# The first product of each inversion level in 64x64 tiles, with the off-diagonal corner zeroed by ScalarE

## What was changed

The first product of a level takes, for each chunk and head, one 64x64 block of a direction as its weights in place of two diagonal 32x32 blocks. The off-diagonal corner in that block must then be zero. ScalarE copies the corner to the slot `GZ` (`corner_taken`), waits for that copy, and writes zeros over the corner; the last product reads the corner from its copy. TensorE waits for both corners ahead of the first product. `GZ` is also the slot of the gated output of the pair before, so ScalarE waits for the store of that output and VectorE waits, before it writes it, until the last product has read the corner. One weave string of VectorE changes.

```diff
-WEAVE.update((("V", 1, t), "stssttsssttssssssssstssssssspspssssstsssstsptsssssspsppsppsssppspsssppsssssspssspspsp") for t in (KT,))
+WEAVE.update((("V", 1, t), "stssttsssttssssssssstssssssspspssssstsssstspsssstsspsppsppsssppspsssppsssssspssspspsp") for t in (KT,))
...
+        off, off_copied = event("corner_taken", 2), event("corner_copied", 2)
...
+        def corner(d):
+            q, a = ((0, H), (3, 0))[d]
+            held = arena[lanes(q), GZ * T:GZ * T + T].rearrange("p (h c n) -> p h c n", h=2, n=H)
+            return held, pblock(d, lanes(q))[:, :, :, a:a + H]
+
+        def corner_block(h, q):
+            return lambda c: arena[lanes(q), GZ * T + (h * NCH + c) * H:GZ * T + (h * NCH + c) * H + H]
+
+        def zero_corner(d):
+            q, col = ((0, C_MASK), (3, C_MASK + 3 * C - 1))[d]
+            return const[lanes(q), None, None, col:col + 1].to_broadcast([H, 2, NCH, H])
...
-                def a_block(h, q, col):
-                    return lambda c: pcols(q // 2, h, c, col * H, col * H + H, lanes(q))
+                def first_product(h):
+                    a = X_ * T + h * NCH * H
+                    for c in range(NCH):
+                        for d in DIRS:
+                            mm = mm64(bank(2 + h, side(d), c * H, c * H + H), pcols(d, h, c, 0, C, side(d)),
+                                      arena[side(d), a + c * H:a + c * H + H], True, True)
+                    mm.then_inc(tm.sem, 1)
...
                             if n == 1:
                                 pe.wait_ge(*pm.at(g, 4 + h))
-                            small(2 + h, four, [a_block(h, q, q % 2) for q in four], [d_block(X_, h, q) for q in four], tm)
+                                pe.wait_ge(*off.at(g, 1))
+                            first_product(h)
                             yield
...
-                        small(2 + h, late, [a_block(h, early[d], 1 - d) for d in DIRS], [d_block(X_, h, q) for q in early], tm)
+                        small(2 + h, late, [corner_block(h, early[d]) for d in DIRS], [d_block(X_, h, q) for q in early], tm)
...
+                    def corner_taken(d):
+                        held, own = corner(d)
+                        if g > 1:
+                            act.wait_ge(s_ya, 16 * (g - 1))
+                        act.activation(held, own, ACT.Copy).then_inc(off_copied.sem, 1)
+                        act.wait_ge(*off_copied.at(g, d))
+                        act.activation(own, zero_corner(d), ACT.Copy).then_inc(off.sem, 1)
+
                     act.wait_ge(*pm.at(g, 2))
                     for h in range(2):
                         for q in (0, 1):
+                            if (q, h) == (1, 1):
+                                corner_taken(0)
                             yield from gather(q, h)
                     act.wait_ge(*pm.at(g, 5))
                     for h in range(2):
                         for q in (2, 3):
+                            if (q, h) == (3, 1):
+                                corner_taken(1)
                             yield from gather(q, h)
...
                                 dve.wait_ge(s_ya, 16 * (g - 2))
+                            if j == 0 and t <= KT:
+                                dve.wait_ge(*tm.at(g - 1, 2 * NLEV + 1))
                             dve.tensor_tensor(slot(GZ, a, b), slot(PT0, a, b), landed("gu", j, j),
                                               ALU.mult).then_inc(ya.sem, 1 if l < DEPTH - 1 else 2)
```

## The program it belongs to

```python
def wkv_scan(S0, decay, k, v, kk, kka, r, reverse):
    def step(S, inp):
        w_t, k_t, v_t, kk_t, kka_t = inp[:5]
        sa = jnp.einsum('bhvk,bhk->bhv', S, kk_t)
        S = (S * w_t[:, :, None, :] - sa[..., None] * kka_t[:, :, None, :]
             + v_t[..., None] * k_t[:, :, None, :])
        y = jnp.einsum('bhvk,bhk->bhv', S, inp[5]) if want_y else None
        return S, y
...
for d, rev in enumerate((False, True)):
    s_ctx, yc = wkv_scan(s0, dec_c, kd_c, v_c, kk_c, kka_c, r_c, rev)
    _, yx = wkv_scan(s_ctx, dec_x, kd_x, v_x, kk_x, kka_x, r_x, rev)
```

## Where the time went without the edit

| | |
|---|---|
| median of 3 runs | 4062.14 us (4060.43 to 4069.28) |
| profiled execution | 4078.1 us, span 4076.3 us |
| TensorE matmuls | busy 3883.9 us (95% of the span), 51,352 instructions |
| VectorE | busy 1687.4 us (41%) |
| ScalarE | busy 1147.3 us (28%) |
| mean granted clock of TensorE | 0.984 |
| pair phases, about | 160 to 1010 us and 2340 to 3210 us |

### Profiler output for the unedited kernel

One profiled execution on the slowest core, in us unless ns is written; L12 is line 12 of the kernel. 1 busy time (PEld: TensorE's weight loads), 2 busy tenths in 40 slices (PEclk: granted clock), 3 DMA queues, 4 the chain that ended last, 5 costly groups with the idle time before them and its releaser, 6 DMA issues.

```text
span 4076.3 us, 111810 instructions
## 1 busy us (share of the span) xinstructions
PE 3883.9 (95%) x51352; PEld 2547.9 (63%) x51352; DVE 1687.4 (41%) x2721; ACT 1147.3 (28%) x2003; POOL 550.6 (14%) x436
## 2 busy tenths in 40 slices
PE   7999999999999999999999989999999999999998
PEld 3566666666555555655555556666666556678887
DVE  2555566654862111322231255555555422122232
ACT  3444444442122000200000344444444221021001
POOL 0000000000022221122232000000000023213443
PEclk8999999999999999999999999999999999999999
DMA  5000000000333222211112300000010253242224
GB/s 205 25 9 25 25 25 25 25 23 28 114 121 108 92 89 95 78 62 54 61 62 67 128 25 9 23 23 23 23 34 21 65 195 115 83 145 88 88 86 131
DMA packets 76337, 277.40 MB, mean 68 GB/s; under 512 B 8672, under 2 KB 13024, under 8 KB 75488
## 3 DMA queue, kind: packets, MB, share of 16 engines
q1 hardware_dynamic: 67968, 235.96, 18.1%
q10 hardware_dynamic: 6624, 29.04, 1.9%
q0 software_dynamic: 1280, 5.24, 0.3%
HBM read 256.58 MB, written 13.63 MB: 66 GB/s over the span
## 4 chain that ended last, share of the span: by engine, by line
PE 88%; DVE 5%; ACT 4%; issue 3%; DMA 1%; POOL 0%; ACTq 0%; DVEq 0%; SPq 0%; POOLq 0%
PE psum L1156 17%; PE psum L1670 16%; PE psum L1040 12%; PE psum L741 9%; PE psum L1467 9%; PE psum L1602 6%; PE psum L1052 5%; PE psum L1562 3%; DVE arena L2359 3%; PE psum L1625 2%; PE psum L1188 2%; PE psum L732 2%; PE psum L1000 2%; PE psum L1018 1%; DMA ring<-w_stream_in 1%
## 5 line engine op out<-in xcount | busy, mean ns | idle before, releaser
L1156 PEld LDWEIGHTS psum<-arena 32*32 32x32 f32 (+3 forms) x40512 | 696.3, 117 | 369.0 <-issue 296.0
L1156 PE MATMUL psum<-arena 32*32 32x32 f32 (+4 forms) x40512 | 789.4, 207 | 97.5 <-issue 65.7
L1040 PE MATMUL psum<-arena,ring 128*128 128x512 f32 (+1 forms) x1408 | 575.8, 526 | 2.8 <-ACT arena L1858 1.6
L741 PE MATMUL psum<-arena,ring 128*128 128x512 f32 (+1 forms) x1264 | 460.5, 522 | 3.8 <-DVE arena L2552 3.8
L741 PEld LDWEIGHTS psum<-arena,ring 128*128 128x128 f32 x1264 | 237.8, 190 | 228.7 <-issue 199.1
L1670 PE MATMUL psum<-arena 128*128 128x384 f32 (+1 forms) x1344 | 368.6, 432 | 0.0
L1040 PEld LDWEIGHTS psum<-arena,ring 128*128 128x128 f32 x1408 | 240.2, 191 | 144.2 <-issue 117.7
L1670 PEld LDWEIGHTS psum<-arena 128*128 128x128 f32 x1344 | 255.4, 190 | 106.4
L1670 PE MATMUL psum<-arena,ring 128*128 128x384 f32 (+1 forms) x1008 | 278.5, 432 | 0.0
L2991 POOL DMA_DIRECT2D ya_spill<-arena x16 | 8.8, 553 | 1989.7 <-DVE arena L2552 1989.7
L1670 PEld LDWEIGHTS psum<-arena,ring 128*128 128x128 f32 x1008 | 191.5, 190 | 79.6
(11 more groups left out here) (175 smaller groups left out, 4432.2 us busy)
## 6 DMA issues: line engine op xcount, KB each, us to landing
ring<-w_stream_in SPq DMA_DIRECT2D x440, 512.0 KB, 3.7
x_spill<-arena ACTq DMA_DIRECT2D x2, 3072.0 KB, 8.7
arena<-x_spill ACTq DMA_DIRECT2D x16, 384.0 KB, 6.4
arena<-ya_spill ACTq DMA_DIRECT2D x6, 768.0 KB, 6.0
ring<-w_stream_in ACTq DMA_DIRECT2D x8, 512.0 KB, 6.7
arena<-x_in ACTq DMA_DIRECT2D x1, 3072.0 KB, 14.3
arena<-ups_in SPq DMA_DIRECT2D x16, 192.0 KB, 2.4
ya_spill<-arena POOLq DMA_DIRECT2D x8, 384.0 KB, 6.5
```

Of the source, the lines that this page charges most:

```text
L741: mm = eng.matmul(psum[0:lhs[k].shape[-1], tile, a - off:b - off], lhsT=lhs[k], rhs=rhs[k][:, a:b], start=(k == 0), stop=(k == len(lhs) - ...
L1040: mm = pe.matmul(bank(j, z=b - a), lhsT=w[k], rhs=hs[k][:, a:b], start=(k == 0), stop=(k == KT - 1))
L1156: return pe.matmul(out, lhsT=lhs, rhs=rhs, start=start, stop=stop, skip_group_check=True)
```

## On the chip

Run time went up by 1.3%.

The changed kernel took 4117.41 us (median of 4, 4115.74 to 4119.30), the kernel before 4063.31 us in the same comparison: ratio 1.0126, 95% interval 1.0114 to 1.0138. It is slower by about 51 us by the ratio and 54 us by the medians, outside the predicted range of 4036 to 4077 us. The two profiled executions lie nearer to each other than the medians, at 4119.3 and 4078.1 us: the one of the kernel before took longer than its median. So a comparison of these two traces has 41 us to account for, and not 54.

The account below looks back on a forecast made before the run. TensorE was taken to set the pace. From 4062 us, 27 us gained (17 products, 10 gaps) and 24 us lost to corner work gave 4059 us, leaned to 4057 us; range 4036 to 4077 us.

Parts of the forecast that it names:

- The new product takes 0.82 us, a gain of 0.13 us, 17 us in all: Inversion products on TensorE: 48 instructions at 17.1 ns take 0.82 us against 0.95 us; 128 x 0.13 = 17 us gained.
- 10 us of the unexplained gaps go away, in proportion to the instructions: TensorE's 65.7 us of gaps in runs of small instructions: removing 6144 of 40,512 instructions saves 10 us.
- The corner work delays TensorE by 1.5 us a pair, 24 us: ScalarE's four copies of 0.85 us a pair, partly hidden, hold up TensorE's inversion products: 16 x 1.5 = 24 us lost.
- no slack: Ahead of TensorE's first inversion product: it starts 0.24 us after TensorE came free, so ScalarE's added copies delay it.
- Other idle time of TensorE can take up some of it, hence 4057: On TensorE: other idle time absorbs some of the corner work's delay, so the forecast leans from 4059 to 4057 us.
- The strongest case on the other side: ScalarE ahead of the gathers: both corners, 3 us a pair, reach TensorE, gaps stay; 4093 us worst, 4075 half; slower 0.29.

## Afterwards

### Why the prediction was wrong

The forecast was 4057 us, between 4036 and 4077; the changed kernel took 4117.4 us and the one before 4063.3. The main cause of the slowdown is the corner work on ScalarE (copying and zeroing the corner, with TensorE waiting for it), not the new product. With the old product and the corner work alone the kernel took 4108.8 us, 41 us over the kernel before on that chip; with the new product and no corner work it took 4072.9 us, ratio 1.0010 (0.9998 to 1.0023). In the changed kernel the corner work costs twice: TensorE idles 25 us for it, and in six of the eight pairs of the first layer the granted clock falls to half behind the idle stretch. With that stretch filled by useless products the clock of the first layer stayed at 1.00 in place of 0.97 and the kernel took 4097.9 us in place of 4117.4, 16 us less by the ratios. About 4 us for the form, 25 for the waits and 16 to 20 for the clock make 45 to 49 of the 51 to 54 us.

That division is an estimate and leaves two things open. With the old product the same waits went with a loss of 41 us, although the clock of the first layer was 0.99. And with as many copies of the same size on ScalarE, but none that TensorE waits for, the kernel still took 27 us more than the one before (4087.1 against 4062.4, runs from 4077 to 4101), of which a trace shows 11 us of waits. So a part of what the corner work costs may be the load on ScalarE by itself.

Point by point:

- *"The new product takes 0.82 us, a gain of 0.13 us, 17 us in all."* Wrong: 1.51 us, a loss of 0.56 us. The figure of 17.1 ns an instruction was taken from a row of 96 instructions in two 32x32 tiles, and carried over to 64x64 tiles by a row of 64 instructions that was taken for two tiles working side by side as well. Those 64 go to four tiles: each half of the rows feeds first its own, then the other half of the columns. One 64x64 tile took 4 x 17.1 = 68 ns from one instruction to its next there; the new product uses two tiles and takes 2 x 31.5 = 63 ns for each. A 32x32 tile takes 4 x 9.9 = 40 ns with four at work. With a second pair of 64x64 tiles added, 96 instructions took 1.53 us, the time of 48; with 32 columns of weights in each tile, 96 took 0.95 us. So 48 instructions in two wide tiles cannot be faster than 96 in four narrow ones: half as many in flight, each over half as long again.
- *"10 us of the unexplained gaps go away, in proportion to the instructions."* Mis-sized: they fell by 47 us, from 65.7 to 18.8. With 51 us of longer products in 14 of 16 pairs against 39 us fewer gaps there, the form alone came out near zero. A clock that the sum did not have helped: 0.990 in the runs of the form alone against 0.986 before, by estimate 16 us. So the errors nearly cancelled: together the terms forecast -27 us, and about +4 was measured.
- *"The corner work delays TensorE by 1.5 us a pair, 24 us."* Right as a sum, 25 us of waits, but by another division: 17.2 us ahead of the first products (six times 1.7 us, six times 0.8, twice 1.1, none in two pairs) and 7.7 us ahead of transposes whose buffers ScalarE freed later, a path that it did not name. The "no slack" rested on one pair, the only one of sixteen in which the kernel before waited for this product's input. And the 24 us are not all that the corner work costs: alone it took 41.
- *"Other idle time of TensorE can take up some of it, hence 4057."* Wrong in sign, and the step that failed on the cost side: the waiting was not made up, and it set off a cost that the sum lacked. Behind it the granted clock was 0.51 for 6.5 us, and the first product took 2.77 us in place of 1.59. The sum took the length of the wait and not what it does to the clock.
- *The strongest case on the other side* (both corners reach TensorE: 4075 us, 4093 at worst) named the right engine, with a chance of 0.29 for any slowdown, but its worst case also lacked the clock. Its 4075 us do not follow from its terms: half of the pairs at 3 us each are 4062 - 17 + 24 = 4069 us, or 4081 us if the other half keep their 1.5 us.

By the Trainium skill's page TensorE: Matmul & The Clock Gate, section LDWEIGHTS (loading the stationary operand), the load of weights takes P / 1.2 ns for P columns, whatever the rows. An estimate from that is 27 ns for 32 columns and 53 ns for 64. The runs agree in direction and nearly in the step (40 ns a tile with 32 columns at 32 and at 64 rows, 63 ns with 64 columns). By that estimate the 24 instructions of each tile take 0.64 us in the old form and 1.28 us in the new one, which has the sign of the measured 0.95 and 1.51 us.

### What to carry to other kernels

Before small matmuls are merged into wider tiles, divide a row's time by the tiles that are really in flight, told from which row and column ranges the loop visits and not from the shape alone: here half as many instructions in two 64-column tiles took 1.51 us where twice as many in four 32-column tiles took 0.95 us. A preparation step put on an engine that is busy just then costs its length, and if TensorE goes idle for it, perhaps nearly as much again in clock (here 25 us of waits and 16 to 20 us of clock): look at the granted clock of the stretch behind each wait. In this kernel, where TensorE is busy 95% of the time, the short waits in 14 of 16 rounds were not taken up by anything later.

### What the runs showed of the hardware

- One 64x64 tile takes about 63 ns between its instructions whether two or four such tiles are at work (1.52 us for 48 instructions in two tiles, 1.53 us for 96 in four). Halving the columns of weights brings it to 40 ns with four tiles at work, halving the rows as well changes nothing (0.95 us for 96 instructions in both cases). Two 32x32 tiles at work took 34 ns each (96 instructions in 1.64 us).
- TensorE's unexplained gaps in runs of small instructions: 65.7 us with 40,512 instructions at the line, the inversion products among them at 9.9 ns an instruction; 18.8 us with 34,368; 43.6 us with 40,512 when the added ones go at 16 ns; 69.4 us with 40,512, all inversion products again at 9.9 ns. Both the number and the pace go with the gaps; their cause was not found.
- In the first layer of the changed kernel waits of 0.74 and 1.72 us with a little work between were followed by 6.5 us at a granted clock of 0.51. With the second wait filled by products the fall did not come. With the old product and the same waits the granted clock of 240 to 1010 us was 0.99, with the new product 0.97. There the clock fell behind four of the six waits of 1.7 us, here behind all six. Why it falls less with the old product was not found. In the second layer, where the waits for the zeros were 0.8 us (once 1.1), the changed kernel's clock was 1.00 (2480 to 3210 us).
